# A decoder layer's tail reordered: halves of two quarters, eight output tiles after each half, first inputs requested earlier

### Which function is being tuned?

```python
h = rmsnorm(x, norm_w)
h_a, b_a, c_a, z_a, q, ..., g_nsa, z_b, g_mix = split(h @ w_in)
a = conv3(c_a * h_a) * b_a * silu(z_a)         # short convolution
b = nsa_attention(q, ..., sigmoid(g_nsa)) * silu(z_b)
g = sigmoid(g_mix)                             # two gates per channel
mixed = g[0] * (a @ w_proj_a) + g[1] * (b @ w_proj_b)
out = rmsnorm(x + mixed @ w_out, final_norm_w)
```

### What was edited?

The four quarters become two halves. In a half, each pair of column blocks is worked for both quarters before the next pair, so a group of four weight blocks serves four steps of 32 matmuls rather than two at its first use. Output tiles no longer alternate with the products: all eight tiles of a half follow it, over four pairs of banks, and tile i waits for the residual of tile i-3. VectorE adds the residual of tile i ahead of the final scaling of tile i-1. The last group's transposed output still goes through bank 6 in the first half, but TensorE no longer waits there until VectorE has read it. `ta` and `tb` of the first quarter are requested within the attention part, after the store of convolution block 28; those of the second quarter right after the attention part, ahead of the final-norm weights and `x` tiles. Buffers move: `mix` of the odd quarters to the space of `u`, two weight blocks (14, 15) to space that is free after the last combine; the weight blocks are requested in a slightly different order.

```diff
+TAIL = [(half, cp, 2 * half + i, 2 * cp + e) for half in range(2) for cp in range(4) for i in range(2) for e in range(2)]
...
+    mix1 = wslot("mix1", at_u, [128, 8, 512])
...
+    place["at"], place["end"] = at_M2, at_M2_end
+    at_late = place["at"]
+    place["at"] += 2 * 4096
...
+    tail_at = [at_wa + 2 * 4096, at_wa + 3 * 4096, at_KS, at_KS + 2 * 4096, at_V, at_wa, at_wa + 4096,
+               at_wc, at_wc + 4096, at_wc + 2 * 4096, at_wc + 3 * 4096, at_KS + 4096, at_KS + 3 * 4096, at_V + 4160,
+               at_late, at_late + 4096]
+    wt = [wslot("wt%d" % i, off, [128, 8, 256]) for i, off in enumerate(tail_at)]
...
-    def pe_out(tt, banks):
-        tensor.wait_ge(s_mix, 8 * (tt // 4 + 1))
+    def tail_bank(m):
+        return (m % 64) % 6
+    def out_banks(tt):
+        return ((6, 7), (0, 1), (2, 3), (4, 5))[tt % 4]
+    def pe_out(tt):
+        half, i = tt // 8, tt % 8
+        if i == 0:
+            tensor.wait_ge(s_mix, 16 * half + 14)
+        elif i == 1:
+            tensor.wait_ge(s_mix, 16 * half + 16)
         if tt == 0:
             tensor.wait_ge(l_wo, 16 * 2)
-        if 1 <= tt <= 12:
-            tensor.wait_ge(s_xadd, 2 * tt)
+            tensor.wait_ge(s_oT, 16)
+        if tt >= 4:
+            tensor.wait_ge(s_xadd, 2 * (tt - 3))
+        banks = out_banks(tt)
         for hf in range(2):
             for k in range(8):
                 mm = tensor.matmul(PS[banks[hf]][:, :], mixs[(tt // 4) % 2][:, k, (tt % 4) * 128:(tt % 4 + 1) * 128], wos[hf][:, k, :],
...
+        for it, (half, cp, tg, c) in enumerate(TAIL):
+            for q, blk in enumerate((0, 2, 1, 3)):
+                m = 4 * it + q
+                if m % 64 >= 6:
+                    tensor.wait_ge((s_sg0, s_m, s_sg1, s_mb)[(m - 6) % 4], (m - 6) // 4 + 1)
+                elif half:
+                    tensor.wait_ge(s_xadd, 2 * (5 + m % 64 // 2) + m % 2 + 1)
+                if half == 0 and tg == 0 and c % 2 == 0:
+                    tensor.wait_ge(l_wt[4 * cp + blk], 16)
+                if c == 0 and q == 1:
+                    tensor.wait_ge(l_a[tg % 2], 16 * (half + 1))
+                if c == 0 and q == 3:
+                    tensor.wait_ge(l_b[tg % 2], 16 * (half + 1))
+                for k in range(8):
+                    src = (hT[:, k, tcols(tg)], tas[tg % 2][:, k, :], hT[:, k, tcols(tg)], tbs[tg % 2][:, k, :])[q]
+                    mm = tensor.matmul(PS[tail_bank(m)][:, :], wt[4 * cp + blk][:, k, (c % 2) * 128:(c % 2 + 1) * 128], src,
+                                       start=(k == 0), stop=(k == 7))
+                mm.then_inc(s_pt, 1)
+            if it == 7:
+                tensor.wait_ge(s_oT, 15)
+                for i in range(4):
+                    tensor.wait_ge(s_ob, 60 + i + 1)
+                    for cc in range(2):
+                        mm = tensor.transpose(psbf(6)[:, cc * 512 + i * 128:cc * 512 + (i + 1) * 128],
+                                              obts[i][:, cc * 128:(cc + 1) * 128], ident[:, :])
+                mm.then_inc(s_job, 1)
+            if it % 16 == 15:
+                for i in range(8):
+                    pe_out(8 * half + i)
...
-            mean_square(tt)
+        for it in range(32):
+            p = it % 2
+            scalar.wait_ge(s_pt, 4 * it + 1)
+            if it >= 2:
+                scalar.wait_ge(s_mix, it - 1)
+            scalar.activation(sgs[p][0][:, :], PS[tail_bank(4 * it)][:, :], AF.Sigmoid).then_inc(s_sg0, 1)
+            scalar.wait_ge(s_pt, 4 * it + 3)
+            scalar.activation(sgs[p][1][:, :], PS[tail_bank(4 * it + 2)][:, :], AF.Sigmoid).then_inc(s_sg1, 1)
+            if it % 16 == 15:
+                for i in range(8):
+                    mean_square(it // 16 * 8 + i)
...
     def dve_residual(tt):
-        banks = (6, 7) if tt < 13 else (2 * (tt - 13), 2 * (tt - 13) + 1)
+        banks = out_banks(tt)
...
+        for it, (half, cp, tg, c) in enumerate(TAIL):
+            p = it % 2
+            vector.wait_ge(s_sg0, it + 1)
+            vector.wait_ge(s_pt, 4 * it + 2)
+            vector.tensor_tensor(sgs[p][0][:, :], PS[tail_bank(4 * it + 1)][:, :], sgs[p][0][:, :], op=ALU.mult).then_inc(s_m, 1)
+            vector.wait_ge(s_sg1, it + 1)
+            vector.wait_ge(s_pt, 4 * it + 4)
+            vector.tensor_tensor(sgs[p][1][:, :], PS[tail_bank(4 * it + 3)][:, :], sgs[p][1][:, :], op=ALU.mult).then_inc(s_mb, 1)
+            vector.wait_ge(s_m, it + 1)
+            vector.wait_ge(s_mb, it + 1)
+            if it == 16:
+                vector.wait_ge(s_po, 8)
+            vector.tensor_tensor(mixs[tg % 2][:, c, :], sgs[p][0][:, :], sgs[p][1][:, :], op=ALU.add).then_inc(s_mix, 1)
+            if it == 7:
+                vector.wait_ge(s_job, len(JOBS) + 1)
+                dve_obt(15, 6)
+            if it % 16 == 15:
+                for i in range(8):
+                    dve_residual(8 * half + i)
+                    if i:
+                        dve_final(8 * half + i - 1)
+                dve_final(8 * half + 7)
...
-        gpsimd.wait_ge(s_y2, 32)
-        for i in range(6, 13):
+        load_tail(6)
+        gpsimd.wait_ge(s_job, JOB["b", 7, 3].k + 1)
+        for i in range(7, 11):
             load_tail(i)
         gpsimd.wait_ge(s_S, N_STEPS)
+        load_tail(11)
+        load_tail(12)
+        gpsimd.wait_ge(s_pv, N_STEPS)
         load_tail(13)
+        pool_combine(15)
+        gpsimd.wait_ge(s_ob, 64)
         load_tail(14)
-        pool_combine(15)
-        gpsimd.wait_ge(s_pv, N_STEPS)
...
                     sync.dma_start(out=a_d[:, j.a, tcols(j.b)], in_=oas[j.i % 3][:, :]).then_inc(t_a[j.i % 3], 16)
+                    if j.i == 28:
+                        sp_load_a(0)
+                        sp_load_b(0)
...
-            sync.wait_ge(s_pt, 32 * (tg - 1))
...
-            sync.wait_ge(t_a[i], 16 * len(range(i, 32, 3)))
+            sync.wait_ge(t_a[i], 16 * len(range(i, 29 if tg == 0 else 32, 3)))
...
-        sp_load_b(0)
-        sp_load_a(0)
+        sync.wait_ge(s_cf3, 16)
+        sync.wait_ge(s_S, N_STEPS)
         sync.wait_ge(s_O, 128)
         sync.wait_ge(s_oa, 32)
         sync.wait_ge(s_zs, 32)
-        sync.dma_start(out=fnw[:, :], in_=dr["fnw_b"]).then_inc(l_fnw, 16)
-        load_x(0)
-        load_x(1)
-        sync.wait_ge(s_ob, 64)
-        load_x(2)
         sp_load_a(1)
         sp_load_b(1)
+        sync.wait_ge(s_ob, 64)
+        sync.dma_start(out=fnw[:, :], in_=dr["fnw_b"]).then_inc(l_fnw, 16)
+        for tt in range(3):
+            load_x(tt)
         sp_store_b(15)
-        sp_load_a(2)
-        sp_load_b(2)
+        for tg in range(2, 4):
+            sp_load_a(tg)
+            sp_load_b(tg)
         for tt in range(16):
-            if tt == 4:
-                sp_load_a(3)
-                sp_load_b(3)
             store(tt)
             if tt + 3 < 16:
                 load_x(tt + 3)
```

More of the change, by code:

```diff
@@ L92 @@
 NX = 10
+JOB_BANKS = 2
 Step = namedtuple("Step", "n kind G g tg hl pieces width first last unit c w")
@@ L315, in build_nc @@
     sgs = [[ar("sg%d" % (2 * p + i), [128, 512], F32) for i in range(2)] for p in range(2)]
[L316 to L320, removed]
     a1 = ar("ta1", [128, 8, 512], BF16)
     b1 = ar("tb1", [128, 8, 512], BF16)
-    xr.append(ar("xr2", [128, D], F32))
+    place["at"], place["end"] = at_M2, at_M2_end
+    at_late = place["at"]
+    place["at"] += 2 * 4096
+    xr = [ar("xr%d" % i, [128, D], F32) for i in range(3)]
+    fnw = ar("fnw", [128, D], F32)
     os_ = [ar("os%d" % i, [128, D], F32) for i in range(2)]
     junk2 = ar("junk2", [128, D], BF16)
+    tail_at = [at_wa + 2 * 4096, at_wa + 3 * 4096, at_KS, at_KS + 2 * 4096, at_V, at_wa, at_wa + 4096,
+               at_wc, at_wc + 4096, at_wc + 2 * 4096, at_wc + 3 * 4096, at_KS + 4096, at_KS + 3 * 4096, at_V + 4160,
+               at_late, at_late + 4096]
+    wt = [wslot("wt%d" % i, off, [128, 8, 256]) for i, off in enumerate(tail_at)]
     tas, tbs, mixs = [a0, a1], [b0, b1], [mix0, mix1]
@@ L580, in pe_attention @@
         tensor.wait_ge(l_q[0], 16 * 2)
-        dense = pe_dense(DENSE, 2)
+        dense = pe_dense(DENSE, JOB_BANKS)
         for s in STEPS:
@@ L612, in pe_tail @@
         tensor.wait_ge(s_O, 128)
-        for j in DENSE[-2:]:
+        for j in DENSE[-JOB_BANKS:]:
             tensor.wait_ge(*read_out(j))
[L615 to L645, removed]
@@ L646, in pe_tail @@
-        tensor.wait_ge(s_mix, 32)
-        for i, banks in enumerate(((6, 7), (0, 1), (2, 3), (4, 5))):
-            pe_out(12 + i, banks)
+        for it, (half, cp, tg, c) in enumerate(TAIL):
[27 more added lines that the diff above has]
+                    pe_out(8 * half + i)
@@ L944, in dve_final @@
             vector.wait_ge(t_out[tt % 2], 16 * (tt // 2))
+        if tt == 0:
+            vector.wait_ge(l_fnw, 16)
         vector.scalar_tensor_tensor(out=os_[tt % 2][:, :], in0=xr[tt % 3][:, :], scalar=stat[:, 90 + tt:91 + tt], in1=fnw[:, :],
@@ L1145, in sp_load_b @@
         if tg >= 2:
```

(2 more changed lines are left out.)

### Where does the old version spend its time?

How to read it: one execution, slowest core, us unless ns; L and a number is a source line. 1 busy time by engine, 2 the same in 40 slices (tenths; PEclk the granted TensorE clock), 3 DMA queues, 4 the chain that set the end, 5 groups by cost and what they waited for, 6 DMA issues and landing times.

```text
span 1198.2 us, 28432 instructions; the slowest of 8 cores (1193.9 to 1198.2 us)
## 1 busy us (share of the span) xinstructions
PE 1116.8 (93%) x9864; PEld 649.3 (54%) x9864; DVE 551.5 (46%) x1196; ACT 714.5 (60%) x1336; POOL 321.7 (27%) x349
## 2 busy tenths in 40 slices
PE   2798899999999999999999999999989999999995
PEld 1347566665666665666666565566544444444442
DVE  2534555544456454455453546655432223434344
ACT  4862677777766777767777765677761113332432
POOL 3311152152361612174505056162226000000000
PEclk9899899999999999999999999999999999999997
DMA  9985330006210400452040009240039931241224
GB/s 234 188 89 54 30 36 21 6 21 59 43 33 25 39 24 6 45 64 26 21 53 9 11 20 139 35 46 20 10 108 185 178 85 36 71 141 36 71 71 158
DMA packets 117782, 76.18 MB, mean 64 GB/s; under 512 B 63117, under 2 KB 110989, under 8 KB 117645
## 3 DMA queue, kind: packets, MB, share of 16 engines
q0 software_dynamic: 88656, 27.42, 24.1%
q1 hardware_dynamic: 28989, 46.95, 13.2%
HBM read 84.98 MB, written 16.78 MB: 85 GB/s over the span
## 4 chain that ended last, share of the span: by engine, by line
PE 80%; DMA 5%; ACT 5%; issue 4%; DVE 4%; POOL 1%; SPq 1%; DVEq 0%; ACTq 0%; POOLq 0%
PE psb L466 18%; PE psb L631 14%; PE psb L542 14%; PE psb L419 9%; PE psb L568 8%; PE psb L440 4%; DMA s_wt<-wpa 4%; PE psb L605 4%; PE psb L428 2%; PE psb L545 2%; DMA s_xt<-x 1%; PE psb L532 1%; PE psb L562 1%; ACT s_Pb L729 1%; PE psb L547 1%
## 5 line engine op out<-in xcount | busy, mean ns | idle before, releaser
L729 ACT ACTIVATE s_Pb<-psb 128x512 bf16<-128x512 f32 (+1 forms) x864 | 461.6, 578 | 183.7 <-PE psb L545 99.0
L466 PE MATMUL psb<-s_hT,s_wc 128*128 128x512 bf16 x1024 | 263.5, 380 | 7.0 <-DVE s_Q L804 2.2
L568 PEld LDWEIGHTS psb<-s_V,s_Pb 128*128 128x128 bf16 x3296 | 196.3, 98 | 126.1 <-issue 16.4
L568 PE MATMUL psb<-s_V,s_Pb 128*128 128x65 bf16 x3296 | 241.2, 193 | 5.6 <-ACT s_Pb L729 4.0
L542 PE MATMUL psb<-s_Q,s_KS 128*128 128x512 bf16 (+3 forms) x640 | 207.3, 348 | 1.7 <-DVE s_Q L804 1.7
L1038 POOL TENSOR_TENSOR s_prod<-s_O_st,s_coef 128x768 f32<-128x768 f32 x64 | 96.0, 1501 | 324.9 <-DVE s_coef L903 324.9
L419 PE MATMUL psb<-s_hT,s_wa 128*128 128x512 bf16 x512 | 132.5, 395 | 17.4 <-ACT s_hT L659 16.1
L466 PEld LDWEIGHTS psb<-s_hT,s_wc 128*128 128x128 bf16 x1024 | 94.6, 98 | 94.8 <-issue 12.5
L631 PE MATMUL psb<-s_hT,s_wt 128*128 128x512 bf16 x512 | 123.9, 386 | 4.3 <-DVE s_O_st L892 2.2
L542 PE MATMUL psb<-s_Q,s_KW 96*128 96x512 bf16 x448 | 118.4, 302 | 2.5 <-DVE s_V L800 2.5
L892 DVE COPY s_O_st<-psb 128x260 f32<-128x260 f32 x128 | 54.5, 426 | 135.2 <-PE psb L568 127.3
(11 more groups left out here) (124 smaller groups left out, 1466.4 us busy)
## 6 DMA issues: line engine op xcount, KB each, us to landing
s_xt<-x SPq DMA_DIRECT2D x16, 512.0 KB, 17.9
s_wc<-w_in POOLq DMA_DIRECT2D x32, 256.0 KB, 9.5
s_xr<-x SPq DMA_DIRECT2D x16, 512.0 KB, 5.3
out<-s_os SPq DMA_DIRECT2D x16, 512.0 KB, 3.8
s_wa<-w_in POOLq DMA_DIRECT2D x10, 512.0 KB, 9.1
scr_a<-s_oas SPq DMA_DIRECT2D x32, 128.0 KB, 1.8
scr_b<-s_obs SPq DMA_DIRECT2D x16, 256.0 KB, 2.2
s_wt<-w_in POOLq DMA_DIRECT2D x8, 512.0 KB, 22.3
```

Source lines behind the costliest of these rows:

```text
L466: mm = tensor.matmul(bank[:, :], wc[s][:, k, :], hT[:, k, tcols(j.b)], start=(k == 0), stop=(k == 7))
L568: mm = tensor.matmul(acc[:, i * 65:(i + 1) * 65], P[:, at:at + 128], V2s[s.g % 2][:, p.kt, vb, :], start=(s.first and p.off == 0 and i == ...
L729: scalar.activation(P[:, 0:s.width], bank[:, 0:s.width], AF.Exp).then_inc(s_exp, 1)
```

### What were the times without the change?

| | |
|---|---|
| time, median of 3 (range) | 1201.06 us (1200.64 to 1201.33) |
| profiled execution: time, span of its slowest core | 1199.28 us, 1198.2 us |
| spans of the 8 cores | 1193.9 to 1198.2 us |
| busy: TensorE, ScalarE, VectorE, GpSimd | 93%, 60%, 46%, 27% |
| first tail matmul; last tail matmul ends | 892.79 us; 1187.29 us |
| granted TensorE clock, 1171 to 1184 us; 1184 to 1198 us | 0.81; 0.70 |
| busy share of the DMA engines, 960 to 1149 us | 26% |
| `xr` request to landing, median of 16 | 5.3 us |
| `tb` request to landing, least, median, greatest of 4 | 7.9, 11.3, 22.0 us |

### What was predicted before the run?

The prediction took TensorE to bound the tail from its first matmul: 15 us of waits and slow matmuls removed, less 4 us of losses, gives 11 us gained, 1201 to 1190 us, range 1185 to 1198.

### Did it help?

The edit saved 0.73% of the run time.

The changed kernel took 1191.67 and 1192.00 us, against a median of 1200.94 us before (1200.64 to 1201.33): a ratio of 0.9927, 95% interval 0.9907 to 0.9947, or 8.8 us faster by that ratio (the medians lie 9.1 us apart). Two further runs of the changed kernel took 1265.47 and 1292.70 us, with the cores of one die at a granted clock of 0.88 to 0.92, which happens in some runs of the kernel before too; such runs are not compared. The forecast was 1190 us, 1185 to 1198.

What follows compares the result with a forecast made beforehand.

Steps and rivals of the forecast that it cites:

- 15 us of gaps and slow matmuls: TensorE's tail: the waits for `ta`, behind the transposes and at the end, with the slow matmuls after them, go; together 15 us.
- 4 us of new losses: Tail: set against the gain for waits for the second quarter's inputs, late last residual and handover between halves; 4 us.
- The end: Last output tiles: TensorE's wait of 4.20 us and 2.8 us of slowness in the last 64 output matmuls go.
- the last tile's 7.5 us: After the last matmuls: the last tile's residual, square, scaling and store stay, 7.5 us from the residual's start.
- The start: First tail blocks: the waits for `ta` (2.85 us) and behind the transposes (2.11), with 1.4 and 1.7 us of slowness, go.
- the wait for the first input: Start of the tail: TensorE's wait of 2.85 us for `ta` goes, with about 1.4 us of a slow block.
- the wait behind the transposes: Start of the tail: TensorE's wait of 2.11 us goes, with 1.7 us in the two slower blocks after it.
- The inputs' price: Second quarter's `ta` and `tb`, requested near 893 among weight loads, needed near 911 and 914: 2 us of waiting allowed.
- three tiles take about 11.8 us: Eight tiles in a row on three `xr` buffers: about 11.8 us per three tiles, where TensorE takes 10.4.
- within 1 to 4: End of the last half: the last residual starts some 1 to 4 us behind its matmuls.
- The handover between the halves: Between the first and second half of the tail: may cost 1 us.

### Why was the prediction right?

The time lay 1.8 us above the forecast and inside the range. Its sum was: 15 us of gaps and slow matmuls on TensorE go, 4 us of new losses come. The total came near; several of its terms did not.

**The main cause of the gain is VectorE's order in the last output tiles**, the residual of the next tile ahead of the scaling of the last one. With the order alone put into the kernel before, it took 0.9965 of its time, 4.2 us less; with the old order put back into the changed kernel, it took 0.9993, so that 8 of the 8.8 us were lost. What the rest of the change adds, step by step, lies within the intervals: 0.9955 with the free banks for the last tiles too, 0.9940 with the start as well, 0.9927 with the halves. With the old order each tile's residual waits for the square, root and scaling of the tile ahead: 4.53 us per tile, where TensorE needs 3.45. VectorE in the kernel before, from the residual of tile 12 to that of tile 13:

```profile
1177.11 1.29 DVE L936 TENSOR_TENSOR s_xr<-psb,s_xr 128x512 f32<-128x512 f32 x2 [1.93 <-PE psb L605]
1180.04 0.17 DVE L940 RECIPROCAL s_stat<-s_stat 128x1 f32<-128x1 f32 x1 [1.64 <-ACT s_stat L744]
1180.44 1.28 DVE L945 SCALAR_TENSOR_TENSOR s_os<-s_xr,s_stat,s_fnw 128x1024 f32<-128x1024 f32 x1 [0.24 <-DVE s_stat L940]
1181.64 1.28 DVE L936 TENSOR_TENSOR s_xr<-psb,s_xr 128x512 f32<-128x512 f32 x2
```

Eight tiles in a row make this chain longer than the five of before, so the reordering by halves needs the new order more than the kernel before did.

**The end: near in size, wrong in reason.** The prediction counted 7 us there as TensorE's: a wait of 4.20 us and 64 output matmuls that took 16.57 us for 13.8. With the end alone changed the kernel before got 5.4 us faster, and in the changed kernel both vanished. But in the changed kernel with VectorE's old order neither stands ahead of the last tiles (128 matmuls in 27.79 us at a granted clock of 1.00), and the time is still lost, because the last residual starts 9.0 us after the last matmul. The chain of the tiles ahead of the last does not appear in the sum, which counts only the last tile's 7.5 us; it was the thing to be removed. The rows above bound what TensorE alone could have given: VectorE stood idle for it only 1.93 us ahead of tile 12's residual and not at all ahead of the later ones, so with the old order an earlier TensorE gains 1.9 us at most (an estimate from these rows; the free banks without the order were not run). Part of TensorE's own wait came out of the order too: with the order alone it fell from 4.20 to 2.6 us.

**The start: the gaps were added up, and the condition for that was not named.** The prediction took 2.85 + 1.4 us for the wait for the first input and 2.11 + 1.7 us for the wait behind the transposes as gained. Taken away alone, in the kernel before, they gained nothing (ratio 0.9999): on the slowest core TensorE then waited 8.4 us for a weight block, until 947.75 us, where the kernel before had it at 947.07. The kernel before told of this in TensorE's timeline and in the chain of work that ended last:

```profile
947.07 1.89 PE L631 MATMUL psb<-s_ta,s_wt 128*128 128x512 bf16 x8 [0.23 <-DMA s_wt<-wpa]
898.08 48.86 DMA s_wt<-wpa
```

The chain runs for 48.9 us through the load of that block, though TensorE waits only 0.2 us at its end on this core; on other cores of the same execution it waits up to 4.6 us for weights. The halves lift this: in the changed kernel the same block still lands at about 947 us, but its first product begins at 988.38, and no core waits for a weight block. With them the gaps of the start do go from TensorE's time on every core, and part of that is paid back in waits for the second quarter's inputs.

**The inputs' price was set too low.** 2 us were allowed for the second quarter's inputs; on the slowest core it was 3.6 us of waiting and 1.7 us of slow matmuls, 5.3, since `tb` landed 20.6 us after its request. The halves bring this need: they use the second quarter's inputs within 20 us of their first matmul. The early request of the first quarter's inputs, which the sum counted as 4.25 us gained, mostly moved the wait: with that request put back to its old place the changed kernel took the same time (0.9929 against 0.9927), and the cores waited 3.0 to 5.6 us for inputs in all, against 2.2 to 5.0.

**That the total came near is in part luck.** On TensorE the sum had 15 us gone and 2 us of new waiting. From the first tail matmul to the last the slowest core needed 12.2 us less (11.3 by the medians of the cores), although the new waiting cost 5.3: gaps that the sum does not list went as well, 2.0 us of them in two slow blocks at the start (3.52 and 2.27 us where 1.89 is undisturbed).

**What the halves themselves bring is small, and its size is left open.** With all the rest of the change on the quarters of before the ratio was 0.9940 (0.9927 to 0.9952) against 0.9927 (0.9907 to 0.9947). They do end the waits for weights (2.1 to 7.2 us by core there, none in the changed kernel), and TensorE's tail is 4.3 us shorter, but eight tiles in a row must wait for their `x` tiles, and the end comes 2.0 us later after the last matmul (11.5 against 9.5).

**Right as forecast:** three tiles take about 11.8 us when their loads of `x` set the pace (measured in the last half, 11.2 to 12.9 us between the residuals of tiles three apart; those of tiles 12 and 15 start at 1172.26 and 1183.63). On the slowest core the last one starts 3.4 us after its matmuls, within 1 to 4 (on another core 4.8); 7.4 us from there to the end, forecast 7.5. The handover between the halves was allowed 1 us and cost none.

### What carries over to other kernels?

When several tiles pass through two engines in turn, let the in-order engine take the next tile's first step ahead of the last tile's closing step: look for a group whose idle time before it is always ended by the other engine, and whose starts lie further apart than the producer's. Before adding up gaps, look at what lands next: a transfer that ends just in time today takes back whatever is removed ahead of it. And read all cores: a wait of 0.2 us on the slowest one stood for 4.6 us on another.

### What did the runs show of the hardware?

Beside the loads of another queue a load took far longer: the same 1 MB of `tb` landed 7.6 us after its request with only `ta` ahead of it (308 GB/s moved from 1001.24 to 1008 us) and 20.6 us after it beside the weight loads (197 GB/s from 900 to 920.5 us), while those took up to 41.6 us. The Trainium skill (page "DMA: Bandwidth & Descriptors", section "Queues, rings and completion order") says that each DMA engine takes turns between the queues that have work, packet by packet. The landing times agree with that; the turns themselves no run here shows.

The longer TensorE had waited, the more cores ran the output matmuls behind slowly: after 4.2 us, 64 of them took 15.4 to 16.6 us on all eight cores; after 2.6 us they took 13.97 on seven and 15.66 on one; after 1.5 us 13.97 on all. The wait alone does not settle it: behind the transposes, after 2.11 us, seven of the eight cores of the kernel before ran two slow blocks, and three of eight once its end was changed. After a wait of 8.41 us the granted clock was 0.50, half of the full rate, and the next block started 3.37 us after the first (947.75 to 951.12) where undisturbed ones start 1.73 us apart. The Trainium skill (page "TensorE: Matmul & The Clock Gate", section "Part 1") lists two states of the clock, 1.2 and 2.4 GHz. The block after the wait of 8.41 us agrees.
